# RMSNorm statistics in the output projection, and KV/Q projection interleaved with attention, in a four-layer encoder trunk

**Trace summary.** How to read it: one execution, slowest core, us unless ns; L and a number is a source line. 1 busy time by engine, 2 the same in 40 slices (tenths; PEclk the granted TensorE clock), 3 DMA queues, 4 the chain that set the end, 5 groups by cost and what they waited for, 6 DMA issues and landing times.

```text
span 10477.4 us, 126611 instructions; the slowest of 8 cores (10446.1 to 10477.4 us)
## 1 busy us (share of the span) xinstructions
PE 9053.9 (86%) x46004; PEld 4149.1 (40%) x46004; DVE 4723.9 (45%) x6145; ACT 1971.0 (19%) x3520; POOL 505.9 (5%) x957
## 2 busy tenths in 40 slices
PE   6788889999987787899999478888899998878997
PEld 4233334544433343344444333333345454333443
DVE  3553553434435535534343445545444343554343
ACT  1212112111021121120201221221121202111201
POOL 0000000000000000000000000000000000000000
PEclk7798888999988888899999688888999998878998
DMA  3122223333421221234344311222234353211343
GB/s 101 23 44 37 37 41 57 67 67 68 73 54 27 39 46 34 35 67 74 67 77 73 144 30 33 37 43 39 49 61 69 65 87 63 35 21 33 61 75 77
DMA packets 150641, 583.33 MB, mean 56 GB/s; under 512 B 17568, under 2 KB 17824, under 8 KB 142368
## 3 DMA queue, kind: packets, MB, share of 16 engines
q0 software_dynamic: 137232, 499.25, 27.9%
q1 hardware_dynamic: 12816, 76.00, 2.0%
HBM read 1049.20 MB, written 25.17 MB: 103 GB/s over the span
## 4 chain that ended last, share of the span: by engine, by line
PE 77%; DVE 14%; ACT 5%; issue 3%; DMA 1%; DVEq 0%; ACTq 0%; POOL 0%; SPq 0%; POOLq 0%
PE ps L416 48%; PE ps L374 16%; DVE tmp L579 7%; ACT sq L390 3%; PE ps L570 3%; PE ps L564 3%; PE ps L483 3%; DVE tmp L575 2%; DVE tmp L580 2%; PE ps L571 1%; PE ps L566 1%; DMA scrA<-xs 1%; PE ps L736 1%; DVE scrA L754 1%; ACT scrB L487 1%
## 5 line engine op out<-in xcount | busy, mean ns | idle before, releaser
L416 PE MATMUL ps<-hi,wsl 128*128 128x512 bf16 (+6 forms) x27840 | 5203.2, 349 | 88.6 <-DVE tmp L409 86.5
L416 PEld LDWEIGHTS ps<-hi,wsl 128*128 128x128 bf16 x27840 | 2512.6, 98 | 2771.0 <-issue 238.3
L374 PE MATMUL ps<-scrA,wsl 128*128 128x512 bf16 (+3 forms) x8704 | 1661.3, 354 | 63.0 <-DVE scrA L683 32.4
L374 PEld LDWEIGHTS ps<-scrA,wsl 128*128 128x128 bf16 x8704 | 803.1, 99 | 921.9 <-issue 104.5
L349 DVE SCALAR_TENSOR_TENSOR hi<-hi,ratio,tmp 128x512 bf16<-128x512 bf16 (+2 forms) x544 | 363.4, 680 | 1283.7 <-ACT tmp L345 1283.4
L564 PE MATMUL ps<-scrB 128*128 128x512 bf16 x708 | 279.2, 517 | 677.3 <-DVE tmp L580 602.1
L579 DVE RECIPROCAL tmp<-tmp 128x512 f32<-128x512 f32 x244 | 818.0, 3353 | 26.5 <-DVE tmp L575 1.9
L554 ACT ACTIVATE scrB<-ps,kb 128x512 bf16<-128x512 f32 x708 | 449.3, 684 | 1307.0 <-PE ps L550 1276.7
L345 ACT ACTIVATE tmp<-ps,gN 128x512 f32<-128x512 f32 (+2 forms) x544 | 342.9, 631 | 1415.2 <-PE ps L374 1396.4
L664 ACT ACTIVATE tmp<-tmp 128x512 f32<-128x512 f32 (+2 forms) x256 | 149.2, 583 | 2261.3 <-DVE tmp L661 2261.3
L575 DVE TENSOR_TENSOR tmp<-ps,esink 128x512 f32<-128x512 f32 x244 | 168.7, 691 | 760.2 <-PE ps L571 760.2
(11 more groups left out here) (93 smaller groups left out, 5536.6 us busy)
## 6 DMA issues: line engine op xcount, KB each, us to landing
wsl<-w_ci POOLq DMA_DIRECT2D x448, 512.0 KB, 5.2
wsl<-w_ai POOLq DMA_DIRECT2D x280, 512.0 KB, 5.1
wsl<-w_ao POOLq DMA_DIRECT2D x112, 512.0 KB, 5.1
wsl<-w_co POOLq DMA_DIRECT2D x112, 512.0 KB, 5.1
scrA<-xs SPq DMA_DIRECT2D x34, 1024.0 KB, 6.0
ys<-scrA SPq DMA_DIRECT2D x16, 1024.0 KB, 3.9
yp<-scrA SPq DMA_DIRECT2D x8, 1024.0 KB, 3.9
cosr<-okd SPq DMA_DIRECT2D x4, 640.0 KB, 4.2
```

Of the source, the lines that this page charges most:

```text
L374: fns.append(lambda en, kc=kc, s=s, e=e, n=n, bank=bank, slot=slot: en.matmul(psum[bank][:, 0:n], wsl[:, slot, kc * 128:(kc + 1) * 128], o ...
L416: fns = [lambda en, kc=kc: en.matmul(psum[bank][:, 0:n], wsl[:, slot, kc * 128:(kc + 1) * 128], hi[:, kc, s:e], start=(kc == 0), stop=(kc ...
```

**Starting point.**

- time before, median of 2 runs: 11576.55 us (11252.05 to 11901.05)
- the profiled execution's own time: 10478.97 us
- its span, slowest core: 10477.4 us (8 cores: 10446.1 to 10477.4)
- mean granted TensorE clock of the cores: 0.888 to 0.895
- busy: TensorE matmul / weight load: 9053.9 us (86%) / 4149.1 us (40%)
- busy: VectorE / ScalarE / GpSimd: 4723.9 us (45%) / 1971.0 us (19%) / 505.9 us (5%)
- chain that ended last: TensorE 77%, VectorE 14%, ScalarE 5%, issue 3%, DMA 1%
- longest line in that chain: projections (L416) 48%, output projection (L374) 16%, reciprocal in the attention core (L579) 7%

**Task.**

```python
def rmsnorm(x, g):
    xf = x.astype(jnp.float32)
    y = xf * lax.rsqrt(jnp.mean(xf * xf, axis=-1, keepdims=True) + EPS)
    return (y * g.astype(jnp.float32)).astype(x.dtype)

def attn_branch(h, pos, tok_ok, w_in, w_out, sink):
    proj = h @ w_in
    q, k, v, z = jnp.split(proj, ...)          # 16 query heads, 4 KV heads of 128
    q = rope(q, pos); k = rope(k, pos)
    # each block of 128 queries sees its own block, both neighbours and 16 meta tokens
    s = jnp.where(mask, scores * scale, NEG)
    p = e / (jnp.sum(e, axis=-1, keepdims=True) + jnp.exp(sink_l - m))
    return (o * jax.nn.silu(z)) @ w_out

def conv_branch(h, tok_ok, w_in, conv_w, w_out):
    b_gate, c_gate, u, z = jnp.split(h @ w_in, 4, axis=-1)
    u = jnp.where(tok_ok[None, :, None], c_gate * u, 0.0)
    y = up[:, :-2] * conv_w[0] + up[:, 1:-1] * conv_w[1] + up[:, 2:] * conv_w[2]
    return ((b_gate * y) * jax.nn.silu(z)) @ w_out

for i in range(4):
    hn = rmsnorm(h, norm_w[i])
    h = h + mixer_i(hn)
```

**Patch.** The change has two parts. First, where a layer is not the last, `out_proj` also gathers the sums of squares for the next layer: right after each `update`, ScalarE squares the new chunk of `hi` and TensorE adds it into one of three reserved PSUM banks by a matmul with ones; after the 16 chunks come the square root and the reciprocal. `rstd_phase` remains only for layer 0, once for each segment, and `rstd` covers the segment. Second, the K, V and Q projections of a group become a generator, and the core of group g is recorded alternately with that of group g+1: after the first and the second half of each block some projection units follow, in proportion. K and V get two buffers. The z projection stays between the cores. The temporary buffers grow from 6 to 8.

```diff
     def out_proj(l, wname, j, t0, t1):
+        subs = subtiles(t0, t1)
+        fuse = l < N_LAYERS - 1
+        rb = [5, 6, 7][:len(subs)] if fuse else []
+        pool = [0, 1, 2, 3, 4] if fuse else ALLB
         for m in range(KC):
             slot = w_acquire(wname, j * KC + m)
-            for (s, e) in subtiles(t0, t1):
+            for si, (s, e) in enumerate(subs):
                 n = e - s
-                bank = gbank(ALLB)
+                bank = gbank(pool)
...
                 P.mm(fns, reads=[("w", slot)] + ogk, writes=[("ps", bank)])
                 update(l, m, s, e, bank, n)
+                if fuse:
+                    qi = rot["sq"] % 3
+                    rot["sq"] += 1
+                    lk = (l + 1) * KC + m
+                    P.op("scalar", lambda en, m=m, qi=qi, lk=lk, n=n, s=s, e=e: en.activation(out=sq[:, qi, 0:n], in_=hi[:, m, s:e], func=AF.Square,
+                                                                                scale=ginv[:, lk:lk + 1]),
+                         reads=[("hi", m, b_) for b_ in range(s // 128, e // 128)] + ["ginv"], writes=[("sq", qi)])
+                    P.mm([lambda en, m=m, qi=qi, n=n, si=si: en.matmul(psum[rb[si]][:, 0:n], onesb[:], sq[:, qi, 0:n],
+                                                                      start=(m == 0), stop=(m == KC - 1))],
+                         reads=[("sq", qi), "onesb"], writes=[("ps", rb[si])])
             w_release()
+        if fuse:
+            for si, (s, e) in enumerate(subs):
+                n = e - s
+                t = gtmp()
+                P.op("scalar", ...)      # square root, psum[rb[si]] -> tmp
+                P.op("vector", lambda en, t=t, n=n, s=s, e=e: en.reciprocal(out=rstd[:, s:e], in_=tmp[:, t, 0:n]),
+                     reads=[("tmp", t)], writes=rsk(s, e))
...
-        rstd_phase(l, r0, r1, rstd, "rstd")
...
-        for g in range(4):
+        def kvq(g):
...                                   # K, V, Q as before, a yield after each subtile or block
+        def zproj(g):
...
+        def core(g):
...                                   # a yield after the exponentials and after the last operation of a block
+        def interleave(main, filler, n_main, n_fill):
+            done_f = 0
+            fill_alive = True
+            for i, _ in enumerate(main):
+                want = ((i + 1) * n_fill + n_main - 1) // n_main
+                while fill_alive and done_f < want:
+                    try:
+                        next(filler)
+                        done_f += 1
+                    except StopIteration:
+                        fill_alive = False
+            if fill_alive:
+                run(filler)
+
+        n_core = 2 * (b1 - b0)
+        n_kvq = len(subtiles(r0, r1)) + nblk + 4 * len(subtiles(t0, t1)) + (2 if first else 0)
+        run(kvq(0))
+        zproj(0)
+        for g in range(4):
+            if g < 3:
+                interleave(core(g), kvq(g + 1), n_core, n_kvq)
+                zproj(g + 1)
+            else:
+                run(core(g))
         out_proj(l, "w_ao", j, t0, t1)
...
         load_segment(seg)
+        rstd_phase(0, 0, L)
         for l in range(N_LAYERS):
```

More of the change, by code:

```diff
@@ L233, in build_nc @@
     assert KC * TMAX >= 16384
-    o_sz, o_kT, o_vv = 0, 4 * TMAX, 4 * TMAX + RMAX
-    o_ck = o_vv + RMAX
+    o_sz, o_kT, o_vv = 0, 4 * TMAX, 4 * TMAX + 2 * RMAX
+    o_ck = o_vv + 2 * RMAX
     o_cv, o_km, o_vm = o_ck + 512, o_ck + 1024, o_ck + 1024 + 64
@@ L242, in build_nc @@
     sz = scrB[:, o_sz:o_sz + 4 * TMAX].rearrange("p (a b) -> p a b", a=4)
-    kT = scrB[:, o_kT:o_kT + RMAX]
-    vv = scrB[:, o_vv:o_vv + RMAX].rearrange("p (a b) -> p a b", b=128)
+    kT = scrB[:, o_kT:o_kT + 2 * RMAX].rearrange("p (a b) -> p a b", a=2)
+    vv = scrB[:, o_vv:o_vv + 2 * RMAX].rearrange("p (a c b) -> p a c b", a=2, b=128)
     ck = scrB[:, o_ck:o_ck + 512].rearrange("p (a b) -> p a b", a=4)
@@ L255, in build_nc @@
     wsl = sb("wsl", [128, NSLOT, D], BF16)
-    rstd = sb("rstd", [128, RMAX], F32)
+    rstd = sb("rstd", [128, L], F32)
     rcol = sb("rcol", [128, RMAX // 128 + 1], F32)
     cosr = sb("cosr", [128, RMAX], F32)
-    NTMP = 6
+    NTMP = 8
     tmp = sb("tmp", [128, NTMP, 512], F32)
@@ L262, in build_nc @@
     ccu = sb("ccu", [128, KC], F32)
-    rstdm = sb("rstdm", [128, 16], F32)
     csm = sb("csm", [128, 2, 16], F32)
@@ L364, in update, with rsk @@
                  reads=hk + [("tmp", t1)], writes=lk)
+    def rsk(s, e):
+        return [("rs", b_) for b_ in range(s // 128, (e + 127) // 128)]
     def out_proj(l, wname, j, t0, t1):
+        subs = subtiles(t0, t1)
+        fuse = l < N_LAYERS - 1
+        rb = [5, 6, 7][:len(subs)] if fuse else []
+        pool = [0, 1, 2, 3, 4] if fuse else ALLB
         for m in range(KC):
             slot = w_acquire(wname, j * KC + m)
-            for (s, e) in subtiles(t0, t1):
+            for si, (s, e) in enumerate(subs):
                 n = e - s
-                bank = gbank(ALLB)
+                bank = gbank(pool)
                 fns = []
@@ L376, in out_proj, with rstd_phase @@
                         start=(kc == 0), stop=(kc == KC - 1)))
-                ogk = [("og", kc, b) for kc in range(KC) for b in range((s - t0) // 128, (e - t0 + 127) // 128)]
+                ogk = [("og", kc, b_) for kc in range(KC) for b_ in range((s - t0) // 128, (e - t0 + 127) // 128)]
                 P.mm(fns, reads=[("w", slot)] + ogk, writes=[("ps", bank)])
                 update(l, m, s, e, bank, n)
-            w_release()
-    def rstd_phase(l, r0, r1, dst, dkey):
+                if fuse:
[8 more added lines that the diff above has]
+                         reads=[("sq", qi), "onesb"], writes=[("ps", rb[si])])
+            w_release()
+        if fuse:
+            for si, (s, e) in enumerate(subs):
+                n = e - s
+                t = gtmp()
+                P.op("scalar", lambda en, t=t, si=si, n=n: en.activation(out=tmp[:, t, 0:n], in_=psum[rb[si]][:, 0:n], func=AF.Sqrt,
+                                                                         bias=epst[:, 0:1], scale=1.0 / D),
+                     reads=[("ps", rb[si]), "epst"], writes=[("tmp", t)])
+                P.op("vector", lambda en, t=t, n=n, s=s, e=e: en.reciprocal(out=rstd[:, s:e], in_=tmp[:, t, 0:n]),
+                     reads=[("tmp", t)], writes=rsk(s, e))
+    def rstd_phase(l, r0, r1):
         for (s, e) in subtiles(r0, r1):
@@ L399, in rstd_phase @@
                  reads=[("ps", bank), "epst"], writes=[("tmp", t)])
-            P.op("vector", lambda en, t=t, n=n, s=s, e=e: en.reciprocal(out=dst[:, s - r0:e - r0], in_=tmp[:, t, 0:n]),
-                 reads=[("tmp", t)], writes=[dkey])
+            P.op("vector", lambda en, t=t, n=n, s=s, e=e: en.reciprocal(out=rstd[:, s:e], in_=tmp[:, t, 0:n]),
+                 reads=[("tmp", t)], writes=rsk(s, e))
     def rope_evac(bank, n, cfn, sfn, tkeys, dst_fn, dst_keys):
@@ L427, in attn_tile @@
         meta_in = (kv_lo == 0)
-        rstd_phase(l, r0, r1, rstd, "rstd")
         nr = r1 - r0
+        RS = rsk(r0, r1)
         P.dma("sync", lambda e: e.dma_start(out=cosr[:, 0:nr], in_=cosd[seg][:, r0:r1]), "cos", writes=["cosr"])
         P.dma("sync", lambda e: e.dma_start(out=sinr[:, 0:nr], in_=sind[seg][:, r0:r1]), "sin", writes=["sinr"])
-        P.op("vector", lambda e: e.tensor_tensor(out=cosr[:, 0:nr], in0=cosr[:, 0:nr], in1=rstd[:, 0:nr], op=ALU.mult),
-             reads=["cosr", "rstd"], writes=["cosr"])
@@ L434, in attn_tile @@
-        P.op("vector", lambda e: e.tensor_tensor(out=sinr[:, 0:nr], in0=sinr[:, 0:nr], in1=rstd[:, 0:nr], op=ALU.mult),
-             reads=["sinr", "rstd"], writes=["sinr"])
+        P.op("vector", lambda e: e.tensor_tensor(out=cosr[:, 0:nr], in0=cosr[:, 0:nr], in1=rstd[:, r0:r1], op=ALU.mult),
+             reads=["cosr"] + RS, writes=["cosr"])
+        P.op("vector", lambda e: e.tensor_tensor(out=sinr[:, 0:nr], in0=sinr[:, 0:nr], in1=rstd[:, r0:r1], op=ALU.mult),
+             reads=["sinr"] + RS, writes=["sinr"])
@@ L436, in attn_tile @@
         if first and not meta_in:
-            rstd_phase(l, 112, 128, rstdm, "rstdm")
             P.dma("sync", lambda e: e.dma_start(out=csm[:, 0, :], in_=cosd[seg][:, 112:128]), "csm", writes=["csm"])
             P.dma("sync", lambda e: e.dma_start(out=csm[:, 1, :], in_=sind[seg][:, 112:128]), "csm", writes=["csm"])
-            P.op("vector", lambda e: e.tensor_tensor(out=csm[:, :, :], in0=csm[:, :, :], in1=rstdm[:, 0:16].unsqueeze(1).broadcast_to([128, 2, 16]), op=ALU.mult),
-                 reads=["csm", "rstdm"], writes=["csm"])
+            P.op("vector", lambda e: e.tensor_tensor(out=csm[:, :, :], in0=csm[:, :, :], in1=rstd[:, 112:128].unsqueeze(1).broadcast_to([128, 2, 16]), op=ALU.mult),
+                 reads=["csm"] + rsk(0, 128), writes=["csm"])
@@ L442, in attn_tile @@
         nblk = r1b - kv_lo
         bank = gbank(GB)
```

(84 more changed lines are left out.)

**Outcome.** Run time went up by 5.8%.

The changed kernel is slower: the median of 13 runs is 12110.74 us, against 11183.67 us for 10 runs of the kernel before. In many executions the cores of one die or of both showed a lowered TensorE clock and took some per cent longer, so the ratio, and every time, span and row from here on, is taken from executions or dies where that was not so (of the changed kernel only core 2 is at hand, whose span of 11258.8 us is 1.7% above such an execution). The ratio is 1.0575 (95% interval 1.0530 to 1.0621): 11068 against 10466 us, 600 us more.

The account below looks back on a forecast made before the run. TensorE's program order was taken to set the time. The terms -900 - 347 + 1120 + 340 gave about +210 us, 2.0% of the profiled span, or 11800 us on the timed median, between 11000 and 12500.

Parts of the forecast that it names:

- Interleaving saves about 900 us: Attention tiles: a core interleaved with K, V and Q takes 95 us instead of 142, saving about 900 us in all.
- The separate statistics phases that go away are worth 347 us: Separate statistics: 306 us busy and 169 us idle on TensorE for 37 subtiles; 27 go, saving 347 us.
- 448 stops of 2.5 us each, 1120 us: Fused output projection: TensorE waits 1.98 us before each ones matmul of 0.52 us, 448 times, adding 1120 us.
- The clock falls to 0.8 in the fused projection, 340 us: Fused output projection, about 1370 us of the old time: idling lowers TensorE's clock to 0.8, adding 340 us.

**Why the prediction was right in its direction and too small.**

The prediction was slower by 2.0%, 11800 us in the measure of the timed median, from 11000 to 12500; measured were 12110.74 us and a ratio of 1.0575. The direction came from the right mechanism, but the loss was nearly three times the forecast, 600 us instead of 210. That 12110.74 us lies in the range says less than it seems to: the range was put around the median of two timed runs, 11576.55 us, while the terms were worked out on an execution of 10478.97 us. The ratios, 1.02 and 1.0575, are the fair comparison.

The main cause of the slowdown is the place of the ones matmul in TensorE's order. It stands right behind its group of 16 matmuls and makes TensorE wait 448 times for evacuation, addition and square, 1144 us in all, and with this idling the projection's matmuls run at a lowered clock. With that matmul recorded two groups later, and nothing else changed, the kernel took 9433 us (median of four cores) instead of 11068 us, and its output projection in the first attention tile 136 us instead of 319.

- *Interleaving saves about 900 us.* Right: with the interleaving alone, without the fused statistics, the kernel took 9628 us against 10467 before, 839 us less. In the nine-block tile a core and the next group's projections were predicted at 95 us instead of 142, 47 us less; with the z projection, which the change leaves as it is, a group takes 126 us instead of 173, also 47 us less.
- *The separate statistics phases that go away are worth 347 us.* Right as far as TensorE's own time shows it: its busy and idle time for separate statistics fell from 475 us to 116 in the changed kernel, 359 us. No run took these phases away by themselves.
- *448 stops of 2.5 us each, 1120 us.* The mechanism was right and the size too small. The term that was too small is the 1.98 us of wait in each stop, the sum of three mean busy times: it left out the hand-offs between the engines. The timeline of one stop shows 0.69 + 0.75 + 0.72 us of work and an idle TensorE for 2.76 us behind a group of 512 tokens. Over all 448 stops, with the fused statistics alone, the wait was 1144.5 us (2.55 us each) where 887 were forecast, and the ones matmuls took 182.6 us where 233 were: 1327 us instead of 1120.
- *The clock falls to 0.8 in the fused projection, 340 us.* Right in kind, too small in size: the mean clock of the first tile's output projection was 0.75, and the projection's matmuls took 2153 us with the fused statistics alone instead of 1661, 492 us more. Most of this is the clock: with the wait filled by matmuls that nobody reads the clock of that stretch went to 0.99, the projection's matmuls to 1734 us, and the kernel from 11068 to 10594 us. So 419 of the 492 us came with the clock; 73 us stayed with the wait filled, and of what they consist is not shown.

The two undersized terms make up 207 + 152 us, about 360 of the 390 us that the forecast was short. With the measured terms the sum is -839 - 359 + 1327 + 492 = +621 us, against 600 measured, so no large error was hidden by another. The two halves of the change also add up as runs: -839 us for the interleaving alone and +1411 us for the fused statistics alone give +572.

The two repairs also divide the loss. With the wait filled the kernel took 10594 us, with the ones matmul recorded later 9433: the first brings the clock back and still spends the waiting time, the second spares both. Of the 1635 us between 11068 and 9433, about 470 thus came from the clock and about 1160 from the waiting itself.

The granted clock around one stop shows how the clock's part of the loss is made: 0.50 (1.2 GHz) for most of a group, full (2.4 GHz) towards its end, full but unused during the wait of 2.76 us, and 0.50 again when the next group begins. The Trainium skill, page "TensorE: Matmul & The Clock Gate", tells in its section "A second HAM failure mode: psum-queue depth-cycling" of another kernel, in which brief idling between groups of matmuls made the clock oscillate between its two levels; the windows here agree, with 0.50 to 0.99 within one group and its wait.

The wait holds up more than the ones matmul. The next group uses the same weights, and its activations were there before the projection began, and yet it started at 860.52 us, behind the ones matmul at 860.31, after TensorE had idled for 2.76 us. The Trainium skill, page "PSUM — Partial Sum Buffer", section "Engine vs sequencer instructions", states that matmuls start and complete in program order; the trace agrees with it.

**What to carry to other kernels.**

Where a small matmul needs a result that other engines make from the group of matmuls just before it, do not record it right behind that group. Two groups later was enough here, and it needs buffers for the values that wait meanwhile (here the three that were there already). Price such a stop by the whole chain with its hand-offs, 2.76 us here for 2.16 us of work, and add the clock: the dense work around the stops took 2153 us instead of 1661. When two changes come together, run each alone; here the gain of one, 839 us, was hidden by the loss of the other, 1411 us.

**What the runs showed of the hardware that was not expected.**

More work made the kernel faster. 5056 matmuls without a reader, 1164 us of TensorE time, took 474 us off the changed kernel: with TensorE idle for 2.76 us behind a group of 512 tokens and 1.72 us behind one of 128, the first attention tile's output projection had a mean clock of 0.75, and with these waits filled 0.99. In the interleaved attention, where VectorE was busy for 77 and TensorE for 79 of 89 us, the clock stayed at 1.00, although the attention core alone had run at 0.67 before.
